# Weights as one stream of 2 MB pairs, ten ring slots, and the first small weights outside the ring

### What is the reference?

```python
h = layer_norm(x)
z = h @ w_in + b_in            # na_q na_k na_v g_q g_k g_v g_out gk_f gk_b gate_a gate_b
y_a = neighbourhood_attention(na_q, na_k, na_v, rpb) @ w_proj_a
la = log_sigmoid(gk_lr @ gk_up + gk_bias) / TAU     # rank 16, twice: forward and back
o = gla(g_q, g_k, g_v, la_f) + flip(gla(flipped, la_b))
y_b = (rms_norm(o) * silu(g_out)) @ w_proj_b
h = layer_norm(ALPHA * h + (sigmoid(gate_a) * y_a + sigmoid(gate_b) * y_b) @ w_out)
ple = (p @ w_ple) * sigmoid(h @ w_ple_gate)
y_c = peer(h)    # 8 heads, best 16 of 16384 experts each: rows of peer_u, then of peer_v
out = layer_norm(ALPHA * h + y_c + ple)
```

### What does the change do?

All large weights come in one tensor `weights` of shape [89, 128, 4096]: two tiles that follow each other in `STREAM` lie side by side in a row of 16 KB, and one load of 2 MB brings both. The ring has ten slots, five pairs, each pair with one semaphore; SP waits until both tiles of the pair ten places back have been used. The three small weights are no longer places of `STREAM`. They go to spare parts of `decays` and `expert_weight_sel`; their loads stand before those of places 2, 4 and 6. GpSimd spreads the low-rank weights, with zeros between, to 64 columns for each of the 16 blocks, so that one product with 48 columns takes the place of two with 16. `low_rank` now follows place 1, `expand(0)` place 4, `expand(1)` place 6 (before: after 2, 3 and 6 large tiles). With ten ring slots `V_RING` becomes 14. Bytes and large products stay the same.

```diff
-RING = 9
+RING = 10
-    for at, tile in ((2, ("rank", 0)), (4, ("up", 0)), (8, ("up", 1))):
-        order.insert(at, tile)
+RANK_AT, UP_AT = 2, (4, 6)
+        rank_pad = decay[:, 0:KC * 4 * RANK]
+        rank_w = decay[:, 2 * BLOCKS * GLA_K:2 * KB * DECAY_W]
+        up_w = w_sel[:, 0:GLA_K]
-        landed = [sem(f"tile_landed_{n}") for n in range(RING)]
+        landed = [sem(f"pair_landed_{n}") for n in range(RING // 2)]
...
-            for pos, (m, k) in enumerate(STREAM):
+            for pos in range(0, len(STREAM), 2):
                 if pos >= RING:
-                    sp.wait_ge(tile_used, pos - RING + 1)
-                if m == "up":
-                    r = 32 * k + RANK
-                    sp.dma_start(slot(pos, 0, GLA_K, r, r + 1), decay_up[k, RANK:RANK + 1]).then_inc(up_bias_landed[k], 16)
-                dst, src = source(m, k)
-                sp.dma_start(dst, src).then_inc(landed[pos % RING], 16)
+                    sp.wait_ge(tile_used, pos - RING + 2)
+                if pos == RANK_AT:
+                    sp.dma_start(rank_w, w_rank).then_inc(rank_landed, 16)
+                for d in range(2):
+                    if pos == UP_AT[d]:
+                        r = 32 * d
+                        sp.dma_start(up_w[r:r + RANK, :], decay_up[d, 0:RANK]).then_inc(up_landed[d], 16)
+                        sp.dma_start(up_w[r + RANK:r + RANK + 1, :], decay_up[d, RANK:RANK + 1]).then_inc(up_bias_landed[d], 16)
+                a = pos % RING * TILE
+                sp.dma_start(ring[:, a:a + 2 * TILE], weights[pos // 2]).then_inc(landed[pos // 2 % (RING // 2)], 16)
...
         def _(pool):
+            pool.memset(rank_pad, 0.0).then_inc(rank_cleared, 1)
+            pool.wait_ge(rank_cleared, 1)
+            pool.wait_ge(rank_landed, 16)
+            pads, packed = (t.rearrange("p (k d r) -> p k d r", k=KC, r=RANK) for t in (rank_pad, rank_w))
+            pool.tensor_copy(pads[:, :, 0], packed[:, :, 0])
+            pool.tensor_copy(pads[:, :, 2], packed[:, :, 1]).then_inc(rank_padded, 1)
...
             def arrive(pos):
-                pe.wait_ge(landed[pos % RING], 16 * (pos // RING + 1))
+                pe.wait_ge(landed[pos // 2 % (RING // 2)], 16 * (pos // RING + 1))
...
             def low_rank():
-                arrive(AT["rank", 0])
+                pe.wait_ge(rank_padded, 1)
                 for k in range(KC):
-                    for d in range(2):
-                        a = (2 * k + d) * RANK
-                        ins = mm(bank(0, 0, T, 32 * d, 32 * d + RANK), slot(AT["rank", 0], a, a + RANK),
-                                 h_t[:, k * T:(k + 1) * T], k == 0, k == KC - 1)
-                ins.then_inc(tile_used, 1)
+                    ins = mm(bank(0, 0, T, 0, 3 * RANK), rank_pad[:, 4 * k * RANK:(4 * k + 3) * RANK],
+                             h_t[:, k * T:(k + 1) * T], k == 0, k == KC - 1)
+                ins.then_inc(rank_done, 1)
...
-            first = AT["up", 1] + 6
+            after[RANK_AT - 1].append(low_rank)
+            for d in range(2):
+                after[UP_AT[d]].append(lambda d=d: expand(d))
+            first = UP_AT[1] + 6
...
+    weights = np.stack([np.concatenate([tiles[m][k] for m, k in STREAM[n:n + 2]], axis=1) for n in range(0, len(STREAM), 2)])
```

More of the change, by code:

```diff
@@ L77 @@
 IN_COLS = {"gq": C_GQ, "nq": C_NQ, "gk": C_GK, "nk": C_NK, "nv": C_NV, "gg": C_GG, "ga": C_GA, "gb": C_GB, "gv": C_GV}
-IN_AT = {m: sum(TILES_OF[n] for n in list(IN_COLS)[:i]) for i, m in enumerate(IN_COLS)}
 def _stream():
@@ L159, in step, with encoder_layer @@
             self.eng.nop(nofuse=True)
-def encoder_layer(nc, x_in, consts, folded, na_bias, w_in, w_rank, decay_up,
-                  w_proj_a, w_proj_b, w_out, p_t, w_ple, peer_wq, keys, w_ple_gate, peer_u, peer_v, out):
+def encoder_layer(nc, x_in, consts, folded, na_bias, weights, w_rank, decay_up,
+                  p_t, keys, peer_u, peer_v, out):
     F32, U32, BF16 = mybir.dt.float32, mybir.dt.uint32, mybir.dt.bfloat16
@@ L317, in encoder_layer @@
         consts_set = sem("consts_set")
+        rank_cleared, rank_padded = sem("rank_cleared"), sem("rank_padded")
+        rank_landed, rank_done, expanded = sem("rank_landed"), sem("rank_done"), sem("expanded")
+        up_landed = [sem("up_landed_0"), sem("up_landed_1")]
         up_bias_landed = [sem("up_bias_landed_0"), sem("up_bias_landed_1")]
@@ L381, in _ @@
         def _(sp):
[L382 to L392, removed]
             for tt in range(BLOCKS):
@@ L518, in expand @@
                     pe.wait_ge(z_abs, 1)
-                arrive(AT["up", d])
+                pe.wait_ge(up_landed[d], 16)
                 pe.wait_ge(up_bias_landed[d], 16)
@@ L523, in expand @@
                     o = fb % 2 * T
-                    ins = mm(bank(fb // 2, o, o + T), slot(AT["up", d], fb * P, (fb + 1) * P, r.start, r.stop), rank_t[r, :],
+                    ins = mm(bank(fb // 2, o, o + T), up_w[r, fb * P:(fb + 1) * P], rank_t[r, :],
                              True, True)
-                ins.then_inc(tile_used, 1)
+                ins.then_inc(expanded, 1)
             def own_columns(c):
@@ L902, in _ @@
                         wait_short_taken(pe, "h2_t")
[L903 to L907, removed]
+                if m in HEAVY:
                     heavy(m, k)
@@ L954, in _ @@
                 ins.then_inc(feat_act, 1)
-            act.wait_ge(tile_used, AT["rank", 0] + 1)
+            act.wait_ge(rank_done, 1)
             for d in range(2):
@@ L1148, in _ @@
             for d in range(2):
-                dve.wait_ge(tile_used, AT["up", d] + 1)
+                dve.wait_ge(expanded, d + 1)
                 dve.tensor_scalar(logs[:, d * half:(d + 1) * half], ps[:, 0:half], 0.0, None, ALU.min).then_inc(z_min, 1)
@@ L1570, in _shared @@
         folded[n % 4, :, n // 4 * FW:(n // 4 + 1) * FW] = tables[name].reshape(FOLD, FW)
-    tiles = []
+    tiles = {}
     for m, at in IN_COLS.items():
@@ L1574, in _shared @@
         cols = D // rows
[L1575 to L1578, removed]
+        tiles[m] = w[:, at:at + cols].reshape(TILES_OF[m], rows, P, cols).transpose(0, 2, 1, 3).reshape(-1, P, D)
+    for m, name in {"pa": "w_proj_a", "pb": "w_proj_b", "wo": "w_out", "wq": "peer_wq", "pg": "w_ple_gate", "ple": "w_ple"}.items():
+        tiles[m] = a[name][0].reshape(-1, P, D)
+    assert len(STREAM) % 2 == 0
+    weights = np.stack([np.concatenate([tiles[m][k] for m, k in STREAM[n:n + 2]], axis=1) for n in range(0, len(STREAM), 2)])
+    return {"folded": folded, "weights": weights,
             "keys": a["peer_sub_keys"][0].reshape(HP, NKEYS, P).transpose(2, 0, 1).reshape(P, HP * NKEYS),
```

### What does the profiler show before the change?

One profiled execution on the slowest core, in us unless ns is written; L12 is line 12 of the kernel. 1 busy time (PEld: TensorE's weight loads), 2 busy tenths in 40 slices (PEclk: granted clock), 3 DMA queues, 4 the chain that ended last, 5 costly groups with the idle time before them and its releaser, 6 DMA issues.

```text
span 766.9 us, 7093 instructions; the slowest of 8 cores (761.8 to 766.9 us)
## 1 busy us (share of the span) xinstructions
PE 515.8 (67%) x3067; PEld 230.0 (30%) x3067; DVE 188.1 (25%) x355; ACT 66.3 (9%) x110; POOL 102.9 (13%) x103
## 2 busy tenths in 40 slices
PE   2999787786897888778655666766565170077674
PEld 1557444363685522222100001101032070071000
DVE  5126100003120010000000001004947998720001
ACT  2235200000020011010000000001020000010000
POOL 0000300000000000000000000000051578543330
PEclk9979798988998989889655555656578555557556
DMA  8999999999999999999999999999999999999994
GB/s 264 321 317 343 347 344 343 329 343 348 344 326 342 344 344 345 335 335 340 349 341 335 341 341 348 345 335 340 345 341 332 338 339 344 344 321 311 325 338 161
DMA packets 35954, 254.37 MB, mean 332 GB/s; under 512 B 4572, under 2 KB 4700, under 8 KB 5086
## 3 DMA queue, kind: packets, MB, share of 16 engines
q1 hardware_dynamic: 26452, 189.68, 72.4%
q0 software_dynamic: 9472, 64.25, 24.9%
HBM read 257.92 MB, written 0.26 MB: 337 GB/s over the span
## 4 chain that ended last, share of the span: by engine, by line
DMA 64%; PE 20%; DVE 9%; issue 3%; POOL 2%; ACT 1%; DVEq 0%; POOLq 0%; ACTq 0%
DMA weight_ring<-w_in 27%; PE psum L477 20%; DMA weight_ring<-peer_v,expert_index_once 8%; DMA weight_ring<-w_out 7%; DMA weight_ring<-w_proj_a 4%; DMA weight_ring<-w_ple_gate 3%; DMA weight_ring<-peer_wq 3%; DMA weight_ring<-peer_u,expert_index 3%; DMA h_features<-peer_v,expert_index_once 3%; DMA weight_ring<-w_proj_b 3%; POOL weight_ring L444 2%; DVE weight_ring L1507 2%; DMA x_normed<-peer_v,expert_index_once 1%; DMA x_normed<-x_in 1%; DVE norm_stats L1122 1%
## 5 line engine op out<-in xcount | busy, mean ns | idle before, releaser
L477 PE MATMUL psum<-h_features,weight_ring 128*128 128x160 f32 (+2 forms) x576 | 115.5, 379 | 16.7 <-DMA weight_ring<-w_in 16.7
L477 PE MATMUL psum<-weight_ring,transposed_a 128*32 128x512 f32 x384 | 78.3, 911 | 50.8 <-DMA weight_ring<-w_ple_gate 23.3
L477 PEld LDWEIGHTS psum<-h_features,weight_ring 128*128 128x128 f32 (+1 forms) x576 | 97.6, 201 | 45.0 <-DMA weight_ring<-w_in 27.3
L477 PE MATMUL psum<-weight_ring,h_features 128*32 128x512 f32 (+1 forms) x640 | 73.5, 580 | 17.9 <-DMA weight_ring<-w_in 17.9
L477 PE MATMUL psum<-decay_logs,decays 128*128 128x32 f32 (+2 forms) x160 | 31.3, 392 | 64.9 <-DVE decay_logs L1499 47.3
L1507 DVE SCALAR_TENSOR_TENSOR weight_ring<-weight_ring,x_normed 128x2048 f32<-128x2048 f32 x24 | 54.6, 2292 | 11.0 <-DMA weight_ring<-peer_u,expert_index 10.9
L477 PEld LDWEIGHTS psum<-decay_logs,decays 128*128 128x128 f32 (+1 forms) x160 | 30.8, 296 | 68.3 <-issue 49.1
L477 PE MATMUL psum<-weight_ring,decay_logs 128*32 128x256 f32 (+1 forms) x192 | 46.5, 512 | 6.5 <-DMA weight_ring<-w_in 6.5
L444 POOL DMA_INDIRECT weight_ring<-peer_u,expert_index x24 | 43.6, 1815 | 35.7 <-DVE weight_ring L1507 26.1
L444 POOL DMA_INDIRECT x_normed<-peer_u,expert_index x4 | 4.8, 1206 | 318.4 <-DVE expert_index L1379 317.6
L477 PE MATMUL psum<-weight_ring,expert_weight_sel 128*32 128x512 f32 x168 | 35.4, 951 | 13.6 <-DMA weight_ring<-peer_v,expert_index_once 12.4
(11 more groups left out here) (253 smaller groups left out, 370.4 us busy)
## 6 DMA issues: line engine op xcount, KB each, us to landing
weight_ring<-w_in SPq DMA_DIRECT2D x104, 1024.0 KB, 23.3
weight_ring<-w_proj_b SPq DMA_DIRECT2D x16, 1024.0 KB, 24.4
weight_ring<-w_out SPq DMA_DIRECT2D x16, 1024.0 KB, 26.1
weight_ring<-peer_wq SPq DMA_DIRECT2D x16, 1024.0 KB, 25.5
weight_ring<-w_ple_gate SPq DMA_DIRECT2D x16, 1024.0 KB, 26.5
weight_ring<-w_proj_a SPq DMA_DIRECT2D x8, 1024.0 KB, 27.1
x_normed<-x_in SPq DMA_DIRECT2D x2, 1024.0 KB, 8.2
weight_ring<-w_ple SPq DMA_DIRECT2D x2, 1024.0 KB, 40.9
```

What stands on the lines that cost most here:

```text
L477: return pe.matmul(dst, lhs, rhs, start=start, stop=stop, skip_group_check=True)
```

### How long did it take before?

| | us |
|---|---|
| median of 3 runs | 769.17 |
| lowest, highest | 767.69, 769.78 |
| the profiled execution | 768.71 |
| its span on the slowest core (7) | 766.9 |
| spans of all cores | 761.8 to 766.9 |
| DMA packets, bytes | 35954, 254.37 MB |

### What happened to the run time?

Run time went down by 0.7%.

The changed kernel takes 763.60 us (median of 6 runs, 761.73 to 764.18), the kernel before, measured with it, 768.85 (6 runs, 767.69 to 770.74): a ratio of 0.993, 95% interval 0.9917 to 0.9944. That is 5.3 us less, where 3.4 were forecast. In a later group of runs the same pair gave 0.994 (0.9927 to 0.9952).

The account below looks back on a forecast made before the run. The prediction took DMA bytes over a rate shared by two cores, plus dry queues, as the bound. Profiled 768.71 us less 1.9 (start gap) and 1.5 (longer rows) gave 765.3, plus 0.5 for the median: 765.8, range 759 to 772.

Parts of the forecast that it names:

- the hole: Loads of core 7 from 30 to 50 us, at 309 GB/s: ten tiles queued ahead close it, 1.9 us gained.
- the rows: Weight loads in 16 KB rows, half the transfers: 12,816 packets fewer, -1.5 us taken from a range of -8.8 to +3.3.
- I take 1.9, as it is the last core's own row: Choice of core 7's full 1.9 us gap at the start over the lower bound of 0.8 shared with core 6.
- if a core other than 7 had a hole of its own: Sign that would show the prediction wrong: a gap in the loads on another core than the slowest.
- Low-rank and up-projections: PE near the start: 32 low-rank passes in 7.5 us, up-projections moved, first all-token tile one to two us later; price 0.
- Pairs and the hand-over: Tiles freed in twos, and weights giving way to gathers: expert list 2.6 us late, VectorE's chain 7.6, covered by idle; price 0.
- the two queues take turns by row: From 548 to 590 us, weights and gathers alternate rows, so longer weight rows put gathers up to 5 us behind.
- Rival (d): Last stages: the gathers' delay exceeds VectorE's slack, expert weights come late; 3 us, 767 to 771; chance 0.04.
- They are not (429 against 341), and at a shared limit it brings 0: Weight loads: engines are not the limit, two cores share the rate, so fewer packets save nothing instead of 8.8 us.
- (a): Weight loads: the rows' fixed price was in the path after all, 7 us more gained, 760 us; chance 0.18.
- (b): All 89 weight transfers: the new layout lowers the steady rate, at 1.2% to 773.5 us; chance 0.18.
- (c): Weight loads: a 16 KB row is carried as two of 8 KB, only the start's gap goes, 767.3 us; chance 0.10.

Follow-up runs that it names:

- Run 5: The changed kernel with each 2 MB transfer reading four blocks of 512 KB in rows of 4 KB: ratio 1.0169 to the kernel before.
- number 10: The changed kernel with three tiles to a transfer, 3 MB in rows of 24 KB, and nine slots: ratio 0.9982 to the kernel before.

### Why was the prediction right, and where its steps were not?

The sign and the range held: 765.8 forecast, 763.6 measured. Two terms of the sum were off, in opposite directions: the hole was put 1.6 us too high and the rows 3.3 too low. That the sum came within 2.2 us is partly luck; the mechanism that it rested on, the hole, was the smaller part of the gain, and the larger part was put near nothing.

**The hole** (1.9, bounds 0.8 to 1.9). Closed as described. Mis-sized: with everything but pairs the ratio is 0.9996, 0.3 us, and 1.2 at most. The step that failed is "I take 1.9, as it is the last core's own row". Which core ends last changes from execution to execution (7 before, 2 after, 1 and 4 in the second profile of the same kernel), while the neighbour of core 2 took some of the rate that its hole left (355 GB/s; core 6, beside core 7, had 344, no more than other cores). The sign "if a core other than 7 had a hole of its own" was itself badly put: core 2 has one in the earlier trace rows. The bound of 0.8 for the pair, or 0.6 us by the mean of the cores from 5 to 60 us, was the better price.

**Low-rank and up-projections** (price 0). Spread forecast at 22.0, seen at 22.8; 7.5 us forecast, 7.11 seen; the memset 0.95 instead of 2.4; up-projections at 38.3 and 46.3 instead of 40.9 and 49.4, the first heavy tile at 57.4 against 57.6. Sizes a little high, the price right.

**Pairs and the hand-over** (price 0). Pairs cost nothing (0.9995, 0.9998). The list of experts came later against the loads by more than the 2.6 us forecast: by 547 us the cores had moved 186.3 MB instead of 184.8, 4.4 us ahead, and the first gather left only 0.3 earlier. The step "the two queues take turns by row" failed: from 560 to 574 us the gathers had 409 packets and the weights 121 (core 2), and before, on core 7, 257 and 381. The equal counts over the whole 42 us of the earlier trace rows were a sum of unequal stretches, and longer rows didn't hold the gathers back. What sets the shares is open. Weights done forecast at 577, seen at 574. Rival (d) fell: VectorE's last product came 6.7 us earlier on core 7, and DMA share from 640 to 670 us was 0.99.

**The rows** (-1.5 of -8.8 to +3.3). This is the term that was most off: -4.8 us, with the same tensor and waits on one chip. The step that failed is "They are not (429 against 341), and at a shared limit it brings 0". 429 GB/s shows that a core can go faster when its neighbour is dry; it does not show that a row's fixed time is hidden while both load. Run 5 shows 8 ns a row, the rates of number 10 show 4 to 9, at 333 to 345 GB/s. The price of 11 ns from the earlier trace rows was somewhat high and the 8.8 us it gave an upper bound, of which 4.8 came back; setting it nearly to zero was the error. Whether the fixed time is spent in the engine or in the memory behind the limit is open: no run separates them.

**The rivals.** (a) had the right mechanism; its 7 us were too much and its 760 too low, since the hole it added was worth little too. Its test was set badly: 341 to 344 GB/s was to speak for the forecast and 346 for (a), but 0.75% of rate is 4.0 us, more than half of (a). (b) fell, with 343 where it wanted 338 or less; its sum comes to 773.9, not 773.5, which changes nothing. (c) fell by the packets.

### What carries over to other kernels?

Where the DMA share is 1.00 throughout, count rows as well as bytes: here a fixed time of 4 to 9 ns for each row on its engine, by the rates of four row lengths, was in the time although a neighbour shared the limit. The gain is lost again where longer transfers free the slots so coarsely that the queue runs dry (number 10). A core that goes faster while its neighbour is idle doesn't prove the opposite; a run with rows of half the length does, in one edit. A hole that only some cores have need not be worth its size on the core that happened to end last: here the mean of the cores gave 0.6 us against 1.9, and the runs 1.2 at most.

### What was not expected of the hardware?

A 2 MB transfer into all 128 partitions ran at 342 to 343 GB/s, the same bytes as two transfers into 64 partitions each at 216 to 223, with the DMA share at 1.00 and 1.01: the share doesn't tell the two apart. One transfer of 2 MB with two 8 KB rows a partition was 2 us slower over the kernel than two of 1 MB with one (1.0021 against 0.9995), and with slots five apart 3 us slower (1.0038); no run says why. And the same kernel had 343 GB/s in one profile and 342 in another, with ratios of 0.993 and 0.994: two profiles differ by more than a tenth slot or a rule of the gathers could bring.
